# Reading all 128 rows in the second score matmul of each pair (index scores and first attention)

**Trace summary.** One profiled execution on the slowest core, in us unless ns is written; L12 is line 12 of the kernel. 1 busy time (PEld: TensorE's weight loads), 2 busy tenths in 40 slices (PEclk: granted clock), 3 DMA queues, 4 the chain that ended last, 5 costly groups with the idle time before them and its releaser, 6 DMA issues.

```text
span 598.9 us, 6924 instructions; the slowest of 8 cores (582.6 to 598.9 us)
## 1 busy us (share of the span) xinstructions
PE 525.9 (88%) x2443; PEld 397.3 (66%) x2443; DVE 451.4 (75%) x886; ACT 293.5 (49%) x468; POOL 160.8 (27%) x135
## 2 busy tenths in 40 slices
PE   4628979999999998999999999687669899999876
PEld 4526656668868874555688898463359588888635
DVE  0796786669859976689278778997965776669976
ACT  3236154452333327577147464266745554466754
POOL 0090000000000345269972028544530000000071
PEclk9999988999999996599999999786878899998998
DMA  8969470213221322000342027808630899995600
GB/s 233 304 210 280 129 264 0 70 27 115 70 71 63 96 88 72 0 1 1 123 138 91 27 84 223 319 1 258 259 142 27 270 322 343 354 321 214 266 0 19
DMA packets 13619, 88.28 MB, mean 147 GB/s; under 512 B 1472, under 2 KB 2384, under 8 KB 4752
## 3 DMA queue, kind: packets, MB, share of 16 engines
q1 hardware_dynamic: 13024, 86.09, 42.7%
q0 software_dynamic: 560, 1.74, 1.2%
HBM read 87.56 MB, written 0.26 MB: 147 GB/s over the span
## 4 chain that ended last, share of the span: by engine, by line
PE 66%; DVE 20%; DMA 8%; ACT 2%; issue 2%; SPq 1%; DVEq 0%; ACTq 0%
PE ps L1280 11%; PE ps L1282 10%; PE ps L1281 10%; DMA raw<-in_stream_dram 8%; PE ps L1831 6%; DVE A L2328 4%; PE ps L1485 3%; DVE A L1951 3%; PE ps L1796 2%; PE ps L1797 2%; PE ps L1512 2%; PE ps L1511 2%; PE ps L1477 2%; DVE Ar L2275 1%; PE ps L1400 1%
## 5 line engine op out<-in xcount | busy, mean ns | idle before, releaser
L1280 PE MATMUL ps<-Bh,whi 128*128 128x512 f32 (+2 forms) x208 | 87.9, 423 | 0.0
L1282 PE MATMUL ps<-Bh,wlo 128*128 128x512 f32 (+2 forms) x208 | 83.0, 399 | 0.0
L1281 PE MATMUL ps<-Bl,whi 128*128 128x512 f32 (+2 forms) x208 | 83.0, 399 | 0.0
L810 ACT ACTIVATE whi<-raw 128x2048 fp32r<-128x2048 f32 (+2 forms) x19 | 34.1, 1793 | 48.9 <-DMA raw<-in_stream_dram 48.9
L1280 PEld LDWEIGHTS ps<-Bh,whi 128*128 128x128 f32 (+2 forms) x208 | 39.5, 190 | 13.8 <-issue 5.2
L1282 PEld LDWEIGHTS ps<-Bh,wlo 128*128 128x128 f32 (+2 forms) x208 | 39.3, 189 | 9.6 <-issue 0.8
L1281 PEld LDWEIGHTS ps<-Bl,whi 128*128 128x128 f32 (+2 forms) x208 | 39.4, 189 | 9.3 <-issue 1.8
L667 POOL COPY A<-A 128x1 f32<-128x1 f32 x4 | 2.7, 666 | 158.9 <-ACT A L930 141.7
L1899 DVE TENSOR_TENSOR wlo<-raw,whi 128x2048 fp32r<-128x2048 f32 (+2 forms) x18 | 38.3, 2126 | 2.9 <-ACT whi L810 2.9
L2328 DVE SCALAR_TENSOR_TENSOR A<-A,vec 128x66 f32<-128x66 f32 x108 | 39.9, 435 | 0.0
L1280 PE MATMUL ps<-Ar,whi 128*128 128x512 f32 x72 | 29.9, 415 | 7.4 <-DVE Ar L2372 5.4
(11 more groups left out here) (399 smaller groups left out, 1405.1 us busy)
## 6 DMA issues: line engine op xcount, KB each, us to landing
raw<-in_stream_dram SPq DMA_DIRECT2D x31, 1024.0 KB, 6.9
A<-in_stream_dram SPq DMA_DIRECT2D x6, 2048.0 KB, 9.7
Rf<-in_stream_dram SPq DMA_DIRECT2D x4, 2048.0 KB, 10.7
Bhf<-in_stream_dram SPq DMA_DIRECT2D x3, 2048.0 KB, 13.3
Blf<-in_stream_dram SPq DMA_DIRECT2D x3, 2048.0 KB, 11.5
A<-in_gate_dram SPq DMA_DIRECT2D x4, 1024.0 KB, 13.0
rawt<-in_stream_dram SPq DMA_DIRECT2D x2, 2048.0 KB, 10.1
R<-in_xT_dram SPq DMA_DIRECT2D x4, 512.0 KB, 8.9
```

The costliest lines, as they stand in the source:

```text
L810: f(whi[:, w % HIS, 0:k * nn], raw[:, ci % RAWS, 0:k * nn], ACT.Copy).then_inc(s_hi, 1)
L1280: mm(dst, wh, xh, start=start, stop=False)
L1281: mm(dst, wh, xl, start=False, stop=False)
L1282: return mm(dst, wl, xh, start=False, stop=stop)
```

**Timings so far.**

| | before |
|---|---|
| time, median of 3 runs | 605.65 us (605.1 to 607.13) |
| the profiled execution's own time | 600.69 us |
| span of its slowest core (core 3) | 598.9 us |
| granted TensorE clock of that core, mean | 0.928 |
| TensorE matmul busy | 525.9 us (88%) |
| VectorE busy | 451.4 us (75%) |
| ScalarE busy | 293.5 us (49%) |
| share of the chain that ended last: PE, DVE, DMA | 66%, 20%, 8% |
| second matmul of an index pair, L1400 | x24, median 438 ns, starts from 93.0 to 130.1 us |
| second matmul of an attention pair, L1512 | x32, median 482 ns, starts from 228.0 to 274.7 us |

**Reference program.**

```python
def dsa_attention(q, k, v, q_idx, k_idx, w_idx):
    ...
    k_top = min(TOPK_MAX, S // 4)
    ...
        logits = jnp.einsum('bqhd,bsd->bqhs', qib.astype(jnp.float32), kf_idx) * (IDX_DIM ** -0.5)
        score = jnp.einsum('bqhs,bqh->bqs', jax.nn.relu(logits),
                           wb.astype(jnp.float32)) * (N_IDX_HEADS ** -0.5)
        causal = key_pos[None, :] <= q_pos[:, None]
        score = jnp.where(causal[None], score, -jnp.inf)
        _, sel = lax.top_k(score, k_top)
        ...
        s = jnp.einsum('bqhgd,bqkhd->bqhgk', qg, k_sel.astype(jnp.float32)) * (HEAD_DIM ** -0.5)
        s = jnp.where(valid[:, :, None, None, :], s, -jnp.inf)
        p = jax.nn.softmax(s, axis=-1)
        o = jnp.einsum('bqhgk,bqkhd->bqhgd', p, v_sel.astype(jnp.float32))
```

**Change tried.** Both second matmuls read all 128 rows of the same tensors instead of the 64 rows of one half. With the low key in both halves, the product gains the low query part times the low key.

```diff
@@ -1393,12 +1393,11 @@
                         if k < 6:
                             qt, h = idx_item(n)
-                            b0, wd = HD * (h % 2), (qt + 1) * P
+                            wd = (qt + 1) * P
                             to = abegin("idx", n)[:, 0:wd]
                             pe.wait_ge(s_qs, h + 1)
                             mm(to, qs[:, h, qt * P:wd], kh[:, 0:wd], start=True, stop=False)
-                            mm(to, qs[b0:b0 + HD, h, qt * P:wd], kl[b0:b0 + HD, 0:wd], start=False,
-                               stop=True).then_inc(s_aux, 1)
+                            mm(to, qs[:, h, qt * P:wd], kl[:, 0:wd], start=False, stop=True).then_inc(s_aux, 1)
                             n += 1
@@ -1502,14 +1501,14 @@
             def scores1(h, qt, dst):
 
-                b0, n = HD * (h % 2), (qt + 1) * P
+                n = (qt + 1) * P
                 pe.wait_ge(s_ql, 2 + h + 1)
...
                 mm(dst, Bh[:, h, qt * P:n], Bl[:, h // 4, 0:n], start=True, stop=False)
-                return mm(dst, Bh[b0:b0 + HD, h, qt * P:n], Bl[b0:b0 + HD, 2 + h // 4, 0:n], start=False, stop=True)
+                return mm(dst, Bh[:, h, qt * P:n], Bl[:, 2 + h // 4, 0:n], start=False, stop=True)
```

**Effect.** Run time went down by 2.7%.

| | before | after |
|---|---|---|
| time, median of four executions each | 606.39 us (605.1 to 607.69) | 589.87 us (587.36 to 592.44) |
| ratio | | 0.9728, interval 0.9679 to 0.9776 |
| span of the slowest core in the profiled execution | 598.9 us | 590.7 us |
| median span of die 0 and of die 1 | 591.3 and 592.0 us | 583.9 and 581.3 us |
| a second comparison, later, on the chip numbered 0 | 601.56 us | 581.18 us, ratio 0.9656 (0.9604 to 0.9708) |

The kernel is 2.7% faster, and 3.4% in the second comparison; which chip the first one ran on isn't recorded. In some executions the cores of one die get a lower clock and the time is some per cent longer, so ratios and their intervals here compare the other executions alone, while medians are over all of them, and a ratio can differ from that of two medians.

What follows compares the result with a forecast made beforehand. TensorE was taken to bound both stages that the change touches. From 605.65 us, 9 us for the index scores and 8.5 for the attention came off, giving about 588 us, range 582 to 597.

Steps and rivals of the forecast that it cites:

- the attention's own term: Attention: 32 pairs times 0.37 or so is 12 us at 2.4 GHz, counted as 8 to 9 us.
- weight loads that are laid open when the row group changes: Index pairs: three matmuls take 0.97 us, columns need 0.57; the 0.40 us is loads not overlapping the neighbour.
- The size of the step: Index scores: 24 pairs times 0.40 is 9.6 us, of which about 9 us arrive at the end.
- the cut for softmax: Attention: ScalarE busy 17.86 and VectorE 21.71 of 23 us, so softmax sets the pace; 12 us becomes 8 to 9.
- The step that missed: Attention clock (0.54): heads at 1.2 GHz gain more than at 2.4; the rival has TensorE staying at 1.2 GHz.
- The strongest other side: Attention and output projection: gappier TensorE stays at 1.2 GHz, costs some 20 us, gains 17: 609 us; chance of slower 0.03.

Runs made afterwards that it cites:

- the second pair of traces: Kernel before and changed kernel, both unaltered, traced again: changed 581.18 against 601.56 us on chip 0; the kernel before's trace from a 596.06 us run on chip 13.

**Why the prediction was right, and where its steps were off.**

**The time.** 588 us was forecast, with 582 to 597 as the range, and 589.87 was measured, against 606.39 for the kernel before. The gain was 16.5 us where 17.5 were forecast, 9 from the index scores and 8.5 from the attention. That it came so close is in part luck: the attention's own term was too large at an equal clock, a clock that rose sooner made up for it, and in that comparison a third clock level took some of the gain away. In the second comparison the gain was 20.4 us.

**What costs is the change between 128 and 64 rows.** The prediction read 0.40 us for each index pair as weight loads that are laid open when the row group changes. The runs show this. With 64 rows in both matmuls of an attention pair, neighbours stand 0.23 us apart for 512 columns, just as with 128 rows in both. With the four 128-row matmuls of a head first and its four 64-row ones behind them, rows and columns were unchanged, and at a mean clock of 0.91 the attention took 56.0 us, against 59.5 in the kernel before and 54.7 with 128 rows everywhere (by the medians of the cores 58.6, 63.9 and 54.6). So neither a 64-row matmul nor its load is slow; a 64-row matmul between 128-row ones is. The weight load ahead of it and the one behind it start only after gaps of 0.31 and 0.19 us in the trace of the kernel before, and with 128 rows they start under the running matmul with no gap. The Trainium skill, "TensorEngine Tiling (Array Packing)", Key Properties, says that changing the tiling mode drains TensorE; the traces agree in that the next load no longer starts under the running matmul, and the two changes around a 384-column matmul cost 0.39 us (0.97 against 0.58 us).

**Index scores: forecast 9 us at the end, 8.6 in the stage, about 6.5 at the end.** The prediction counted 24 pairs at 0.40, 9.6 us. By the starts a pair got 0.39 us shorter with 256 columns, 0.38 with 384 and 0.41 with 512. The stretch from first to last pair went from 37.3 to 29.1 us in the second pair of traces (29.6 in the first) and the rest of the last projection from 13.1 to 12.7. Once, where ScalarE copies the high parts of the queries between its relus, TensorE now waits for it, and two starts lie 0.89 us apart instead of 0.23. The size of the step held, but not all of it reached the end: with this part alone the ratio was 0.9892 (0.9856 to 0.9928), which is 6.5 us of 601, and the stage ahead of the attention gave 1.6 us back at 1.2 GHz.

**Attention: forecast 8.5 us, measured 9.3 (63.9 to 54.6), but for a reason that was half missing.** The prediction took 0.37 us for each of 32 pairs, 12 us or more, and cut them to 8 or 9 because ScalarE and VectorE would set the pace. At 2.4 GHz the four pairs of a head took 2.71 us by their starts and take 1.60, which is 0.28 us a pair and 8.9 us in all instead of 12. That softmax then takes over is borne out for the first part of the attention: with the attention part alone, cores with a mean clock of 0.88 and of 0.94 took 55.4 and 55.3 us, so a slower TensorE cost next to nothing there, and on core 0 of the changed kernel the chain runs over VectorE for 28.8 of the first 36.6 us. In the last third it runs over TensorE for 16.9 of 18.3 us. What the prediction had not seen is that the clock comes back sooner. Two cores with the same mean clock of 0.91 over the attention compare the gaps alone, core 4 of the kernel before and core 4 of the kernel after:

```profile
223.10:282.60 59.50, 57.46 (x226) 34.03 (x226) 47.27 (x122) 41.76 (x103) 43.24 (x29) 0.91 0.02 7
219.00:273.70 54.70, 47.62 (x225) 32.68 (x226) 46.15 (x122) 41.69 (x103) 41.32 (x28) 0.91 0.02 7
```

That is 4.8 us, little more than half of the 8.5 forecast, so the cut for softmax was too small. But core 3 of the kernel before had a mean clock of 0.82 there and took 65.0 us; 13 of 16 cores in two traces of that kernel spent 20 to 24 us of the attention at 1.2 GHz, and those of the changed kernel, in its two traces, 3 to 14 us. The other 4 to 5 us of the gain are time at 1.2 GHz that is either gone or no longer on the path. The step that missed is the reading of the clock as something that the change could only leave as it was or make worse.

**The strongest other side didn't come.** A TensorE with more gaps was feared to stay at 1.2 GHz through the attention and the output projection, at 609 us. TensorE did stand idle longer (busy 14.43 of 20 us instead of 18.79), and yet the granted clock rose, to 0.83 in the first 20 us from 0.54. The busy times don't compare as work: 63 matmuls ran in the one stretch and 42 in the other, and their records are longer at the lower clock. With 64 rows in both matmuls, packed as closely, the attention had 17.1 us at 1.2 GHz (median of the cores), with the four wide and the four narrow matmuls of a head in two groups 17.1 too (10.2 on three cores), with 128 rows everywhere 6.8, and in the kernel before 20.5 to 24 on most cores. So both fewer changes of rows and more rows went with a shorter stretch, and what brings the clock back sooner stays open.

**What hid a part of it in the first trace.** There the stages behind the attention took 4.3 us more than before (176.2 and 130.0 us against 173.9 and 128.0), and the one before it 3.3. In that execution every core shows 41 to 76 us at a granted clock of 0.81, the output projection among them. In the second comparison the same kernel's trace shows none, gives nothing back behind the attention, and the kernel took 581.18 against 601.56 us. So that loss is not a cost of the changed instructions themselves. It even begins ahead of them: the clock is 0.81 from about 60 us on, over code that both kernels share, and no changed matmul starts before 88 us. All four executions of the first comparison have lower mean clocks (0.909 to 0.934 by core) than the four of the second (0.933 to 0.955), so the traced one was probably not alone in it. What brought it on isn't known; none of the seven other traces, two of them of the kernel before, has it. The Trainium skill, "TensorE: Matmul & The Clock Gate", Seeing it yourself, tells of a peak-current limiter that takes a whole die to 13/16 of the clock (81%) once three of its cores run dense matmuls. The level of 0.81 agrees. That a die goes as a whole doesn't: on die 1, cores 4 and 5 had 4.9 us of it from 190 us on, and cores 6 and 7 7.5 us from 186 on. And one and the same kernel had it in one trace and not in the other. The 3.3 us ahead of the attention lie mostly in stretches at 1.2 GHz (on four cores some at 0.81 too), which differ from core to core in every trace: a core with none of it took 83.1 us for that stage and one with 10.2 us took 88.0. In the changed kernel's second trace the stage took the 84.7 us of the kernel before.

**Main cause.** The gain comes from two stretches in which 64-row matmuls stood between 128-row ones, and each change of the number of rows kept TensorE from loading the next weights under the running matmul. In the second pair of traces the index stretch lost 8.6 us of such gaps around 24 narrow matmuls, 0.38 to 0.41 us each, and the attention lost 9.3 us, 4.8 of them at equal clock, the rest with an earlier return to 2.4 GHz. These 17.9 us stand against 16.5 measured in the first comparison, where the clock of 0.81 took some back, and 20.4 in the second; the last 2.5 us there are not accounted for by the traces.

**What to carry to other kernels.**

When a narrow matmul stands between full ones, look at the distances of the starts, not at the durations: here 64 rows instead of 128 saved nothing and cost about 0.39 us a time in the index scores and 0.28 in the attention, and reading the other half (or a duplicated operand) took it away. Where the full width isn't possible, put matmuls of the same width behind one another. And once the gaps are gone, ask which engine is next: in the first part of the attention it was VectorE, where a faster TensorE buys nothing more, and in the last third it was mostly still TensorE.

**What the runs showed of the hardware.**

- Changing between 128-row and 64-row matmuls laid bare the weight load on both sides: 0.31 and 0.19 us without a load ahead of them, by which the matmuls came 0.39 us later in all, for 384 columns at 2.4 GHz; 64-row matmuls among themselves cost nothing extra.
- A high busy share in the record doesn't mean a high clock: 18.79 busy of 20 us (42 matmuls) went with 0.54 in the kernel before, 14.43 of 20 (63 matmuls) with 0.83 in the changed one. At equal spacing of the score matmuls, 64 rows had 0.66 over the first 25 us of the attention where 128 rows had 0.86; whether the rows or the changes around them made that isn't shown.
- A third granted level, 0.81, showed on all cores in one traced execution of the changed kernel, from about 60 us on, before any changed instruction, and in none of the seven other traces.
- A VectorE operation on 128x4 elements took 4.28 us beside GpSimd's 4.55 us operation on 128x2048, and 4.36 beside 4.54 in the kernel before; both times the two ended within 0.05 us of each other. At its shortest it took 0.17 us. That GpSimd's operation held it up is read from the timelines alone, and not tried.
